# A four-slot ring of 4 KB weight items, and expert steps given due times over a group

## What was changed

The ring keeps its 16 KB per partition, now as four slots of 4 KB (`SLOT`). Gate, output and query weights come as quarter items: two of the eight row chunks by 512 columns, 4 KB in one run per partition. A gate quarter serves two successive gate steps (p even and p odd), and its slot comes free when the second has used it. The branch weights come as three items in place of two, and the first-phase projection and value weights as two each. Gate step 13 of a group moves ahead of the merge of its first section, step 14 and 15 move up one place with it, and phases 0 to 2 take 5, 4 and 3 gate steps in place of 4 each. In `expert_shares` a step now also has a due time, spread evenly over 0.8 of the time between the routings of two groups (except in the last group); the modelled cost of an expert step is 1.35 in place of 1.45 and TensorE steps of the head and of the late section weigh 0.85 in place of 1.12. Ahead of a group's second section the program places expert steps at least up to the 19th of that group's first section, in place of the 12th, now at the `tanh` step rather than at the first merge. At gate step 20 it places them at least up to the 19th of the second section of the group before; the kernel before placed them there up to the 12th of the group's own first section. The ends of an expert block (gelu, norm, store) come some steps later in the next block.

```diff
--- before
+++ after
 ITEM = KC * 256
-RING = 2
+SLOT = 1024
+RING = 4
 ...
-    first += [("merge", 0, k, 1.5) for k in range(12)] + section_outs(0) + gate_steps(HALF_GATES + 1)
-    second = [("norm", 0, 1, 0.0)] + gate_steps(HALF_GATES + 2)
+    first += gate_steps(HALF_GATES + 1) + [("merge", 0, k, 1.5) for k in range(12)] + section_outs(0) + gate_steps(HALF_GATES + 2)
+    second = [("norm", 0, 1, 0.0)] + gate_steps(HALF_GATES + 3)
     second += [("turn", 0, k, 1.5) for k in range(2 * ST)] + sum([query_steps(0, k) for k in range(4)], [])
     second += [("match", 0, k, 1.2) for k in range(2 * ST)] + [("route", 0, tt, 0.5) for tt in range(ST)]
-    return first, second + sum([gate_steps(p) for p in range(HALF_GATES + 3, GATES)], [])
+    return first, second + sum([gate_steps(p) for p in range(HALF_GATES + 4, GATES)], [])
 ...
-    share = [12 * n // 3 for n in range(4)]
+    share = [0, 5, 9, 12]
 ...
-            out += [("br", 2 * g - 1, h) for h in range(2)] + [("o", 2 * g - 1, q) for q in (2, 3)]
+            out += [("br", 2 * g - 1, b) for b in (2, 1, 0)] + [("o", 2 * g - 1, n) for n in range(4, 8)]
         if g < NG:
-            out += [("v", g), ("a", g, 0)] + [("gate", g, p) for p in range(HALF_GATES + 1)]
-            out += [("br", 2 * g, h) for h in range(2)] + [("o", 2 * g, q) for q in range(4)]
-            out += [("gate", g, HALF_GATES + 1), ("gate", g, HALF_GATES + 2)]
-            out += [("q", 2 * g, k) for k in range(4)] + [("k", 2 * g)]
-            out += [("gate", g, p) for p in range(HALF_GATES + 3, GATES)]
+            out += [("v", g, h) for h in range(2)] + [("a0", g, h) for h in range(2)] + [("gate", g, n) for n in GATES_FIRST]
+            out += [("br", 2 * g, b) for b in (2, 1, 0)] + [("o", 2 * g, n) for n in range(8)]
+            out += [("gate", g, n) for n in GATES_NEXT] + [("q", 2 * g, n) for n in range(8)] + [("k", 2 * g)]
+            out += [("gate", g, n) for n in GATES_LAST]
     return out
 
 
+GATES_FIRST, GATES_NEXT, GATES_LAST = range(0, 28), range(28, 32), range(32, 2 * GATES)
 ...
-            if kind == "merge" and a == 0 and sec >= NS:
-                nxt = max(nxt, SECTION_STEPS * (sec - NS + 1) + 12)
+            if kind == "tanh" and sec >= NS:
+                nxt = max(nxt, SECTION_STEPS * (sec - NS + 1) + 19)
             if kind == "gate" and a == (GATES - 4, 0) and 0 < g < NG - 1:
-                nxt = max(nxt, SECTION_STEPS * NS * g + 12)
+                nxt = max(nxt, SECTION_STEPS * (NS * g - 1) + 19)
             busy = max(busy, now) + dve + EXPERT_US * (nxt - lo)
-            now += 1.12 * pe
+            now += (.85 if kind in HEAD_KINDS or s < 0 else 1.12) * pe
             if kind in ("tanh", "turn"):
-                ahead = TIGHT_AHEAD if kind == "tanh" else EXPERT_AHEAD
-            while nxt < ready and max(busy, started) + EXPERT_US <= now + ahead:
-                busy = max(busy, started) + EXPERT_US
+                ahead = 8.0 if g == NG else TIGHT_AHEAD if kind == "tanh" else EXPERT_AHEAD
+            while nxt < ready:
+                own, k = nxt // (NS * SECTION_STEPS), nxt % (NS * SECTION_STEPS)
+                due = started
+                if own + 1 < NG and routed:
+                    due = max(due, routed[own] + SPREAD * k * (routed[own + 1] - routed[own]) / (NS * SECTION_STEPS))
+                if max(busy, due) + EXPERT_US > now + ahead:
+                    break
+                busy = max(busy, due) + EXPERT_US
                 nxt += 1
             now = max(now, busy - ahead)
             out[(g, n)] = range(lo, nxt)
             if kind == "route" and a == ST - 1:
                 ready, started = SECTION_STEPS * (sec + 1), busy + 8.0
+                if s == 0:
+                    times.append(started)
     out["rest"] = range(nxt, ALL_STEPS)
-    return out
-
-
-EXPERT_US, EXPERT_AHEAD, TIGHT_AHEAD = 1.45, 3.0, -0.5
-SHARES = expert_shares()
+    return out, times
+
+
+EXPERT_US, EXPERT_AHEAD, TIGHT_AHEAD = 1.35, 3.0, -0.5
+SPREAD, ROUTED = .8, []
+for _ in range(3):
+    SHARES, ROUTED = expert_shares(ROUTED)
 ...
-        wring = sb("wring", [P, RING, ITEM])
+        wring = sb("wring", [P, RING, SLOT])
 ...
             def used(item):
 ...
-                elif kind == "gate":
-                    sp.wait_ge(gate_done, GATES * n + item[2] + 1)
 ...
+                elif kind == "oh":
+                    sp.wait_ge(out_done, 2 * ST * n + ST)
+                else:
+                    m, part = item[2] // PARTS, item[2] % PARTS
+                    parts_done, done, twos = {"gate": (gate_part, gate_done, GATES // 2), "o": (out_part, out_done, 2),
+                                              "q": (query_part, query_done, 2)}[kind]
+                    if part < PARTS - 1:
+                        sp.wait_ge(parts_done, (PARTS - 1) * (twos * n + m) + part + 1)
+                    else:
+                        sp.wait_ge(done, 2 * (twos * n + m) + 2)
 ...
             def load(*item):
 ...
+                elif kind == "gate":
+                    m, part = item[2] // PARTS % 6, item[2] % PARTS
+                    src = w_merge[layer, 3 * (m % 2) + m // 2][:, SLOT * part:SLOT * (part + 1)]
+                elif kind in ("oh", "qh"):
+                    q = item[2]
+                    src = (w_out if kind == "oh" else w_query)[layer, q // 2][:, ITEM * (q % 2):ITEM * (q % 2 + 1)]
+                else:
+                    m, part = item[2] // PARTS, item[2] % PARTS
+                    src = (w_out if kind == "o" else w_query)[layer, m][:, SLOT * part:SLOT * (part + 1)]
+                sp.dma_start(view, src).then_inc(landed, 16)
 ...
+            def weight(kind, sec, m, part, first):
+
+
+                if SECTIONS[sec][1] > 0 and (kind == "q" or m == 0):
+                    w = (arrived if first and part % 2 == 0 else held)(kind + "h", sec, 2 * m + part // 2)
+                    return w[:, SLOT * (part % 2):SLOT * (part % 2 + 1)]
+                return (arrived if first else held)(kind, sec, PARTS * m + part)
 ...
-                        w = (arrived if part == 0 else held)("gate", g, p)
-                        n = part // 2
-                        for c in range(KC // 2 * (part % 2), KC // 2 * (part % 2 + 1)):
-                            mm = pe.matmul(gate_bank(p)[:, SW * n:SW * (n + 1)], w[:, c, P * n:P * (n + 1)],
-                                           xT[:, c, SW * (p // HALF_GATES):SW * (p // HALF_GATES + 1)],
-                                           start=(c == 0), stop=(c == KC - 1), skip_group_check=True)
+                        w = (arrived if p % 2 == 0 else held)("gate", g, PARTS * (p // 2) + part)
+                        for c in range(2):
+                            for n in range(2):
+                                kc, lo = 2 * part + c, 512 * c + 256 * (p % 2) + P * n
+                                mm = pe.matmul(gate_bank(p)[:, SW * n:SW * (n + 1)], w[:, lo:lo + P],
+                                               xT[:, kc, SW * (p // HALF_GATES):SW * (p // HALF_GATES + 1)],
+                                               start=(kc == 0 and n == 0), stop=(kc == KC - 1), skip_group_check=True)
+                        if part < PARTS - 1 and p % 2 == 1:
+                            mm.then_inc(gate_part, 1)
                         if part == PARTS - 1:
                             mm.then_inc(gate_done, 1)
 ...
             def expert_step(at):
 
                 b, e = at // NEXP, at % NEXP
-                if e == 4 and BLOCKS[b][0] != BLOCKS[b - 1][0]:
+                if e == 6 and BLOCKS[b][0] != BLOCKS[b - 1][0]:
                     expert_gates(BLOCKS[b][0])
-                if e == 3 and b > 0:
+                if e == 6 and b > 0:
                     expert_finish(b - 1)
-                if e == 9 and b > 0:
+                if e == 18 and b > 0:
                     store(b - 1)
 ...
             def expert_step(n):
 ...
-                if e == 12 and sec != BLOCKS[b - 1][0]:
+                if e == 13 and sec != BLOCKS[b - 1][0]:
                     expert_gates(sec)
-                if e == 6 and b > 0:
+                if e == 10 and b > 0:
                     expert_finish(b - 1)
```

More of the change, by code:

```diff
@@ L340, in cost, with expert_shares @@
             "turn": (1.5, 0.0), "query": (1.72, 0.0), "match": (1.2, 0.0), "route": (0.0, 9.0)}[step]
-def expert_shares():
-    out, now, busy, nxt, ready, started, ahead = {}, 0.0, 0.0, 0, 0, 0.0, EXPERT_AHEAD
+def expert_shares(routed):
+    out, times, now, busy, nxt, ready, started, ahead = {}, [], 0.0, 0.0, 0, 0, 0.0, EXPERT_AHEAD
     for g in range(NG + 1):
@@ L538, in home @@
                 n = RING_AT[item]
[L539 to L544, removed]
+                return wring[:, n % RING, :], item_landed[n % RING], 16 * (n // RING + 1)
             name = item[0] if len(item) == 2 else f"{item[0]}{item[2]}"
@@ L566, in used @@
                 kind, n = item[0], item[1]
[L567 to L568 removed]
```

(67 more changed lines are left out.)

101 lines of the change are left out of this document (52 added, 49 removed).

## What the kernel has to compute

```python
def peer_ffn(x, w_q, sub_k1, sub_k2, u_tab, v_tab):
    ...
        q = jnp.einsum('td,dhc->thc', xb, w_q)
        s1 = jnp.einsum('thc,hkc->thk', q[..., :half], sub_k1).astype(jnp.float32)
        s2 = jnp.einsum('thc,hkc->thk', q[..., half:], sub_k2).astype(jnp.float32)
        ...
        idx = jnp.take_along_axis(cidx, pos, axis=-1)
        g = jax.nn.softmax(top, axis=-1)
        act = jax.nn.gelu(jnp.einsum('thkd,td->thk', u_tab[idx], xb).astype(jnp.float32))
        return jnp.einsum('thk,thkd->td', (g * act).astype(v_tab.dtype), v_tab[idx])

def hybrid_layer(x, w_in, ...):
    (sb_q, sb_k, sb_v, nsa_q, ck, cv, sk, sv, wk, wv, nsa_g, mb_q, mb_k, mb_v, merge_g) = jnp.split(x @ w_in, split_points, axis=-1)
    ...
    g = jax.nn.sigmoid(merge_g).reshape(B, S, N_BRANCHES, D)
    mix = g[:, :, 0] * (o_sb @ w_br_sb) + g[:, :, 1] * (o_nsa @ w_br_nsa) + g[:, :, 2] * (o_moba @ w_br_moba)
    x = layer_norm(DEEPNORM_ALPHA * x + mix @ w_out, ln1_g, ln1_b)
    return layer_norm(DEEPNORM_ALPHA * x + peer_ffn(x, peer_wq, peer_k1, peer_k2, peer_u, peer_v), ln2_g, ln2_b)
```

## Where the time went without the edit

| | |
|---|---|
| median time, us | 3107.05 |
| profiled execution: its own time, us | 3105.69 |
| profiled execution: span, us | 3103.9 |
| mean granted TensorE clock | 0.864 |
| TensorE busy, us | 2401.1 (77%) |
| VectorE busy, us | 2024.3 (65%) |
| DMA, mean GB/s over the span | 250 |
| chain that ended last | PE 50%, DVE 16%, DMA 15%, POOL 10% |

### Its profile

The page is one execution under the profiler, slowest core; times in us unless marked ns, Lnnn a source line. Parts: engine busy times, 40 slices in busy tenths (PEclk is TensorE's granted clock), DMA queues, the critical chain, the costliest instruction groups (busy, mean ns, idle before and its releaser), DMA issues.

```text
span 3103.9 us, 29613 instructions
## 1 busy us (share of the span) xinstructions
PE 2401.1 (77%) x10408; PEld 1488.7 (48%) x10408; DVE 2024.3 (65%) x4057; ACT 764.9 (25%) x1507; POOL 1258.7 (41%) x1028
## 2 busy tenths in 40 slices
PE   8998877967998988897798986995999899772000
PEld 5663555644544365665463565573555356542000
DVE  0113275687885457668774586487886468769888
ACT  2342212203344322210333210311444332200000
POOL 0000053453652035445660256163464024625776
PEclk9998988987998999898898898996899899886555
DMA  4222288786874368978893489696687358967998
GB/s 144 82 89 81 82 317 314 285 290 222 294 278 151 109 227 327 377 282 304 312 332 127 171 323 400 254 332 230 237 288 256 122 175 307 393 252 259 325 358 306
DMA packets 290356, 776.93 MB, mean 250 GB/s; under 512 B 20768, under 2 KB 135584, under 8 KB 280608
## 3 DMA queue, kind: packets, MB, share of 16 engines
q0 software_dynamic: 147456, 536.94, 47.6%
q1 hardware_dynamic: 139872, 227.79, 21.0%
q10 hardware_dynamic: 2880, 10.31, 0.8%
HBM read 766.56 MB, written 8.39 MB: 250 GB/s over the span
## 4 chain that ended last, share of the span: by engine, by line
PE 50%; DVE 16%; DMA 15%; POOL 10%; issue 6%; ACT 2%; DVEq 0%; ACTq 0%
PE ps L929 15%; POOL rows L728 10%; PE ps L780 8%; DMA wring<-in_merge 7%; PE ps L960 7%; DVE x L1379 5%; DMA rows<-in_table_v,idx 4%; PE ps L766 3%; PE ps L995 3%; DMA rows<-in_table_u,idx 3%; PE ps L809 3%; DVE rows L1366 2%; PE ps L858 2%; PE ps L1039 2%; PE ps L1021 2%
## 5 line engine op out<-in xcount | busy, mean ns | idle before, releaser
L728 POOL DMA_INDIRECT rows<-in_table_u,idx x512 | 641.5, 1253 | 965.6 <-DVE idx L1480 460.9
L728 POOL DMA_INDIRECT rows<-in_table_v,idx x512 | 617.0, 1205 | 864.7 <-DVE x L1379 594.1
L929 PE MATMUL ps<-xT,wring 128*128 128x256 f32 x3072 | 802.9, 414 | 154.2 <-DMA wring<-in_merge 124.6
L929 PEld LDWEIGHTS ps<-xT,wring 128*128 128x128 f32 x3072 | 614.7, 206 | 344.6 <-issue 218.0
L1379 DVE SCALAR_TENSOR_TENSOR x<-rows,wts,x 128x1024 f32<-128x1024 f32 x512 | 657.3, 1284 | 93.7 <-DMA rows<-in_table_v,idx 56.9
L1366 DVE CUSTOM_DVE_ANT_0 rows<-rows,x 128x1024 f32<-128x1024 f32 x512 | 616.4, 1224 | 124.1 <-DMA rows<-in_table_u,idx 119.6
L960 PE MATMUL ps<-KA,QA 33*128 33x512 f32 (+7 forms) x576 | 267.1, 563 | 71.0 <-DVE negm_c L1585 59.5
L1241 ACT ACTIVATE scratch<-scratch,negm 128x640 f32<-128x640 f32 (+7 forms) x192 | 143.3, 747 | 482.6 <-DVE negm L1614 482.3
L1614 DVE CUSTOM_DVE_ANT_0 scratch<-ps,cst 128x128 f32<-128x128 f32 (+3 forms) x192 | 87.0, 456 | 199.8 <-PE ps L960 199.0
L780 PE MATMUL ps<-wring,G 128*128 128x512 f32 x384 | 194.1, 646 | 23.5 <-DMA wring<-in_w_out_h 17.6
L960 PEld LDWEIGHTS ps<-KA,QA 33*128 33x128 f32 (+1 forms) x576 | 94.2, 205 | 196.5 <-issue 106.6
(11 more groups left out here) (181 smaller groups left out, 2505.6 us busy)
## 6 DMA issues: line engine op xcount, KB each, us to landing
wring<-in_merge SPq DMA_DIRECT2D x96, 1024.0 KB, 9.1
wring<-in_w_out_h SPq DMA_DIRECT2D x24, 1024.0 KB, 6.9
wring<-in_w_query SPq DMA_DIRECT2D x16, 1024.0 KB, 7.8
wring<-in_merge SPq DMA_DIRECT2D x16, 768.0 KB, 8.7
G<-in_w_query SPq DMA_DIRECT2D x12, 1024.0 KB, 9.7
G<-in_x SPq DMA_DIRECT2D x16, 512.0 KB, 4.4
G<-in_ln SPq DMA_DIRECT2D x8, 1024.0 KB, 7.1
rows<-in_table_u,idx POOLq DMA_INDIRECT x512, 7.3
```

What stands on the lines that cost most here:

```text
L728: pool.indirect_dma_start(rows[:, n % GATHER_SLOTS, :], None, tab_u if table == "u" else tab_v, bass.IndirectOffsetOnAxis(ap=idx[:, GT * ( ...
L929: mm = pe.matmul(gate_bank(p)[:, SW * n:SW * (n + 1)], w[:, c, P * n:P * (n + 1)], xT[:, c, SW * (p // HALF_GATES):SW * (p // HALF_GATES + ...
```

## On the chip

The edit saved 6.0% of the run time.

The kernel takes 2917.7 us, the median of four runs (2901.61 to 2923.18 us), where before took 3104.43 us. The ratio is 0.9395, with a 95% interval of 0.9343 to 0.9446: 187 us less.

A forecast was written before the change was run, and what follows sets the result against it. The prediction took TensorE with gaps as the bound up to about 2840 us, then the gathers. Gains of 75, 30 and 15 us less a cost of 25 us made 95 us less: 3012 us, range 2935 to 3100 us.

The forecast's parts named there:

- The direction: Whole kernel: faster, 95 us less; chances 0.74 for faster by over 1%, 0.15 within 1%, 0.11 slower.
- both places: Two kinds of TensorE gap up to about 2840 us: waiting for weights in the ring, and VectorE arriving late with work.
- the addition: Whole kernel: gains of 75, 30 and 15 us make 120 us; against a cost of 25 us, the sum is 95 us less.
- VectorE's side: VectorE late with work for TensorE, and leftover expert steps ahead of the end: gains of 30 and 15 us.
- 30 us at the softmax: Four TensorE waits on negm_c, 59.5 us: evenly lying expert steps and block ends moved back take away half, 30 us.
- 15 us at the end: Last stretch: one section's gathers, 204 us, stay; slightly fewer leftover expert steps ahead of it give 15 us.
- Waits for weights: TensorE's 31 ring waits, 145.9 us: quarters landing in about 5 us, freed three quarter steps ahead, remove half, 75 us.
- The cost that did not come: Ring: a quarter's slot held over two gate steps blocks loading ahead where the second is far away; costs 25 us.
- The way to the other side: Group ends: late-due steps pile up, forced ahead of the merge; TensorE waits four times 30 us more, about 3150 us.

The follow-up runs named there:

- long runs in the old ring: Kernel before, with each 1 MB gate item laid out as one run of 8 KB per partition in place of eight of 1 KB; 3106.64 us, ratio 1.0003.

## Afterwards

### Why the prediction was wrong: two gains that were added need each other

The forecast was 3012 us, 95 us less; the kernel took 2918 us, 187 us less. The direction and both places were right; the size was half of it, and the time lies below the range of 2935 to 3100 us.

**The main cause.** Between the two routings of a group (first section, then second) two things were late for TensorE: the weights of the last gate steps, and VectorE's sums for the merge, because too many expert passes stood ahead of them in VectorE's program. Curing one of the two lets the other be waited for. With the ring changed alone the kernel took 3055.4 us, with the expert steps moved alone 3055.1 us, 49 us less each, give or take some 15 us; with both, 187 us. The ring alone cut TensorE's waits on weights from 167 to 34 us, and its waits on VectorE and ScalarE rose from 239 to 369 us: the sum stayed, 406 and 403 us. VectorE still ran 323 expert passes between these routings in the first three groups (328 before), and 208 in place of 175 of them after the second section's merge had begun. In one wait of 18.9 us for such a sum VectorE started ten passes ahead of it, and each had waited 0.4 to 0.8 us for its gathered rows. With the expert steps moved alone the passes were 259 and 141, but TensorE still waited 163 us for weights. With both changes the passes are 248 and 153, the waits on weights 37 us, and those on VectorE and ScalarE 258 us, far below the 369 us of the ring alone though not below the 239 us of before.

**The step that failed: the addition.** The prediction took 75 us from the weights, less 25 us for quarter slots held over two gate steps, and 45 us from VectorE's side (30 us at the softmax, 15 us at the end), and added them, as if each gain stood by itself. The net prices, 50 and 45 us, are close to what either part brought alone, 49 us, but that is luck: with the ring alone 133 us of waits on weights went and 130 us of others came, and what was gained is about what TensorE's busy time fell by at a higher clock (54 us). The other 89 us of the gain come only when both are changed, and nothing in the forecast stood for that.

**Waits for weights: mis-sized.** Half of 146 us were to go; 121 us went (gates 119.6 to 21.6 us, output 14.5 to none listed, query 11.8 to 3.2 us). The reason was read from the median landing of 9.1 us over the whole span, and a quarter was to land in about 5 us. Where it counts, in the last gate steps beside the expert gathers, a 1 MB gate item in 1 KB runs landed after 15.3 us (18 us in the two groups beside it), and in the part of the program without gathers after 5.6 us; quarters in 4 KB runs took 7.6 us there. The DMA engines were full there, and while both queues had work they got the same number of packets (757 and 757 in 9 us), so that weights in 1 KB runs got 89 GB/s, and in 4 KB runs 205 GB/s (335 and 333 packets in 6 us). Putting 1 KB runs back into the kernel after the change cost 67 us.

**A term was left out: the clock.** TensorE's busy time fell from 2401 to 2340 us with the same matmuls, as the mean granted clock rose from 0.864 to 0.895. During a wait of 7.46 us the granted clock fell from 1.00 to 0.50, and the eight gate matmuls behind the wait took 3.75 us in place of 1.99 us. A wait for weights was priced at its own length only.

**The cost that did not come.** Slots held over two gate steps were to cost 25 us where gate steps lie far apart. With the ring alone the long stretches, up to the routing of a group's first section, got shorter by 27 us, though each held a gate step more.

**VectorE's side.** The wait at the first softmax fell by 22 us (59.5 to 37.1 us), where 30 us were forecast, and the end, from the last routing on, by 9 us, where 15 us were. What does it was credited to the even spread and the later block ends. Taking the due times out cost 46 us; putting the block ends back gave 2922.8 us, no loss that can be told from noise; putting back the build-time model's numbers (the cost of an expert step, the weight of TensorE's steps, one step's cost and the lead in the last group) cost 120 us, with 177 expert passes in place of 153 between the second section's merge and its routing. So the numbers bring most; which of them is open, as is what the points up to which expert steps are forced bring, or the new shares of gate steps by phase.

**The way to the other side** that was named, expert steps that pile up at the group ends, did not come: from the merge of the second section to its routing the first three groups took 44 us less. (Four times 30 us on the forecast would have made 3132 us, and not the 3150 us named.)

The account closes: TensorE's waits on weights, VectorE and ScalarE fell from 406 to 295 us, 111 less; its busy time 62 less; the end 9 less; together 182 of 187 us.

### What to carry to other kernels

Before two cures are priced apart, see whether they stand in the same stretch: if the engine's next wait there has another releaser, either cure alone mostly changes the name of the wait, and a trial of one part (here 49 us, or nothing for long runs in the old ring) says little about the pair. A releaser that is hidden behind another shows in no row of waits: before, TensorE waited for no merge sum between the routings of the second group, and with the ring alone 18.9 us. When two DMA queues are both full, give the one that must not be late runs as long as the other's (tried here with 1, 4 and 8 KB against gathers of 4 KB rows). Read landing times in the stretch that waits, not as a median over the span, and add to each long wait of TensorE the slow matmuls behind it.

### What the runs showed of the hardware that was not expected

In 9 us in which the gathers and a gate item were both on their way, the two DMA queues moved 757 packets each, of 3.6 KB for the gathers and 1.1 KB for the weights; with gate weights in 4 KB runs, 335 and 333 packets in 6 us, and as many bytes for either. With 1 KB runs put back into the kernel after, it was 766 and 765 in 9 us. Turns went by packets, and bytes followed the length of the rows. Over the whole span this does not show: 227.8 MB of SP's loads took 21.0% of the engines in 139,872 packets before and 22.0% of a shorter span in 73,696 packets after, 652 and 642 us. Fewer, longer rows did not move faster by themselves; each turn carried more bytes.
